# Conditioning vectors summed by halves of the model width, and the last gate's sums behind attention

## The diff under test

1. The order of the conditioning halves becomes: first halves of sh1 and sc1, second halves of both, then the rest. Only the first half of sc1 is left on TensorE; its second half goes to VectorE.
2. x is transposed and modulated by halves of the model width. Between them TensorE runs the first two of the four pieces of three chunks, ("qi", 0), ("qi", 1) and ("xl", 0), and the last two behind the second half. The pieces are loaded in that order, and `JOB_PAIR` names the PSUM pair of each job outright, so that three of them stay open.
3. The small tail projection ("kiwi", 0) now comes behind the three chunks; before, it stood behind the first. The index keys and queries, which need it, follow as before. VectorE's list from the fourth pair on is the same up to the ninth.
4. The sums of gt2, pairs 10 and 11, go from between the k and v chunks to behind the attention probabilities; their totals stand ahead of ("wo", 3), and the diagonals of gt2 wait for them.

```diff
@@ -64,9 +64,9 @@
 CHUNKS = [(w, c) for w, n in (("qi", 2), ("xl", 2), ("gl", 2), ("q", 2), ("k", 2), ("v", 2), ("wo", 4), ("pq", 4))
           for c in range(n)]
 
-ADA = [(g, half) for g in (SH1, SC1, GT1, SC2, SH2, GT2) for half in range(2)]
-
-ADA_PE = (1, 3)
+ADA = [(SH1, 0), (SC1, 0), (SH1, 1), (SC1, 1)] + [(g, half) for g in (GT1, SC2, SH2, GT2) for half in range(2)]
+
+ADA_PE = (1,)
 PAIR_PIECES = 2 * NPIECE
 _dve = [(i, n) for i in range(len(ADA)) if i not in ADA_PE for n in range(PAIR_PIECES)]
 _pe = [(i, n) for i in ADA_PE for n in range(PAIR_PIECES)]
@@ -77,27 +77,40 @@
 ADA_BEFORE = {i: _pairs[n - 2] for n, i in enumerate(_pairs) if n >= 2}
 
 
-JOBS = [("par", 0, "dve"), ("row", 0, "act"), ("row", 1, "act")] + [("zt", i, "act") for i in range(4)]
-JOBS += [("ada", 0, "dve"), ("ada", 1, "dve"), ("row", 2, "act"), ("row", 3, "act"), ("par", 1, "dve")]
-JOBS += [("ada", 2, "dve"), ("ada", 3, "dve")]
-JOBS += [("qi", 0, "act"), ("kiwi", 0, "act"), ("qi", 1, "act"), ("ada", 4, "dve"), ("xl", 0, "act")]
+JOBS = [("par", 0, "dve"), ("row", 0, "act"), ("zt", 0, "act"), ("zt", 1, "act"), ("row", 1, "act")]
+JOBS += [("ada", 0, "dve"), ("ada", 1, "dve")]
+JOBS += [("zt", 2, "act"), ("zt", 3, "act"), ("par", 1, "dve"), ("ada", 2, "dve"), ("ada", 3, "dve")]
+JOBS += [("qi", 0, "act"), ("qi", 1, "act"), ("xl", 0, "act"), ("kiwi", 0, "act"), ("ada", 4, "dve")]
 JOBS += [("kit", 0, "act"), ("qit", 0, "act"), ("qit", 1, "act"), ("ada", 5, "dve"), ("xl", 1, "act")]
 JOBS += [("lg", i, "act") for i in range(6)] + [("ada", 6, "dve")]
 JOBS += [("gl", 0, "act"), ("gl", 1, "act")] + [("gate", i, "act") for i in range(4)]
-JOBS += [("ada", 7, "dve"), ("q", 0, "act"), ("ada", 8, "dve"), ("q", 1, "act"), ("k", 0, "act"), ("ada", 9, "dve")]
-JOBS += [("k", 1, "act"), ("ada", 10, "dve"), ("v", 0, "act"), ("ada", 11, "dve")]
+JOBS += [("q", 0, "act"), ("q", 1, "act"), ("ada", 7, "dve"), ("k", 0, "act"), ("ada", 8, "dve")]
+JOBS += [("k", 1, "act"), ("ada", 9, "dve"), ("v", 0, "act")]
 JOBS += [("qt", 0, "act"), ("qt", 1, "act"), ("kt", 0, "act"), ("kt", 1, "act")]
 JOBS += [("at", 0, "dve"), ("at", 1, "dve"), ("at", 2, "dve"), ("v", 1, "act")]
 JOBS += [("pt", 0, "act"), ("pt", 1, "act"), ("pv", 0, "act"), ("pt", 2, "act"), ("pv", 1, "act"), ("pv", 2, "act")]
 JOBS += [("bc", (GT1, 0), "act"), ("bc", (GT1, 1), "act"), ("wo", 0, "dve")]
 JOBS += [("bc", (SC2, 0), "act"), ("bc", (SC2, 1), "act"), ("wo", 1, "dve")]
-JOBS += [("bc", (SH2, 0), "act"), ("bc", (SH2, 1), "act"), ("wo", 2, "dve"), ("wo", 3, "dve")]
+JOBS += [("bc", (SH2, 0), "act"), ("bc", (SH2, 1), "act"), ("wo", 2, "dve")]
+JOBS += [("ada", 10, "dve"), ("ada", 11, "dve"), ("wo", 3, "dve")]
 JOBS += [("ut", 0, "act"), ("ut", 1, "act"), ("skt", 0, "act"), ("skt", 1, "act")]
 JOBS += [("bc", (GT2, 0), "act"), ("bc", (GT2, 1), "act"), ("ut", 2, "act"), ("ut", 3, "act")]
 JOBS += [("pq", "first", "act"), ("sc", "first", "act"), ("pq", 0, "act"), ("sc", 0, "act")]
 for _c in range(1, 4):
     JOBS += [("pq", _c, "act"), ("sc", _c, "act")]
 JOB_AT = {(kind, i): n for n, (kind, i, _) in enumerate(JOBS)}
+
+
+EARLY = [("qi", 0), ("qi", 1), ("xl", 0)]
+EARLY_PAIR = {("zt", 2): 2, ("zt", 3): 2, ("par", 1): 2, ("ada", 2): 2, ("ada", 3): 2,
+              ("qi", 0): 3, ("qi", 1): 0, ("xl", 0): 1, ("kiwi", 0): 2}
+JOB_PAIR = []
+for _kind, _i, _ in JOBS:
+    JOB_PAIR.append(EARLY_PAIR.get((_kind, _i), (JOB_PAIR[-1] + 1) % 4 if JOB_PAIR else 0))
+
+
+PIECES = [(job, q) for part in range(2) for job in EARLY for q in (2 * part, 2 * part + 1)]
+PIECES += [(job, q) for job in CHUNKS if job not in EARLY for q in range(NPIECE)]
 JOB_ENG = [e for _, _, e in JOBS]
 BC_SEEN = [i for k, i, _ in JOBS if k == "bc"]
 
@@ -331,10 +344,10 @@
 
         def await_piece_used(eng, n):
 
-            if n % NPIECE == NPIECE - 1:
-                await_job(eng, CHUNKS[n // NPIECE])
+            if PIECES[n][1] == NPIECE - 1:
+                await_job(eng, PIECES[n][0])
             else:
-                eng.wait_ge(pieces_used, n - n // NPIECE + 1)
+                eng.wait_ge(pieces_used, sum(q < NPIECE - 1 for _, q in PIECES[0:n + 1]))
 
         def await_ada_used(eng, n):
 
@@ -374,21 +387,18 @@
         def _(sp_):
             for b in range(TB):
                 sp_.dma_start(xres[:, b, :], x[0, b * P:(b + 1) * P, :]).then_inc(x_landed[b], 16)
-            await_ada_used(sp_, 2 * 2 * PAIR_PIECES - ARING)
-            n = 0
-            for kind, col in CHUNKS:
+            await_ada_used(sp_, 2 * PAIR_PIECES - ARING)
+            for n, ((kind, col), q) in enumerate(PIECES):
                 w, c0 = SRC[kind]
-                for q in range(NPIECE):
-                    if n == LATE:
-                        sp_.wait_ge(z2_ready, TB)
-                    elif LATE < n < LATE + RING:
-                        sp_.wait_ge(u2_ready, TB)
-                    elif n >= RING:
-                        await_piece_used(sp_, n - RING)
-                    place, landed, _ = piece_place(n)
-                    src = w[0, q * PIECE_K * P:(q + 1) * PIECE_K * P, c0 + col * CW:c0 + (col + 1) * CW]
-                    sp_.dma_start(place, src.rearrange("(k p) n -> p k n", p=P)).then_inc(landed, 16)
-                    n += 1
+                if n == LATE:
+                    sp_.wait_ge(z2_ready, TB)
+                elif LATE < n < LATE + RING:
+                    sp_.wait_ge(u2_ready, TB)
+                elif n >= RING:
+                    await_piece_used(sp_, n - RING)
+                place, landed, _ = piece_place(n)
+                src = w[0, q * PIECE_K * P:(q + 1) * PIECE_K * P, c0 + col * CW:c0 + (col + 1) * CW]
+                sp_.dma_start(place, src.rearrange("(k p) n -> p k n", p=P)).then_inc(landed, 16)
             for b in range(TB):
                 for half in range(2):
                     sp_.wait_ge(out_ready, 2 * b + half + 1)
@@ -446,10 +456,12 @@
                     g.tensor_tensor(diag_of(vec, i), eye.to_broadcast([P, 2, 4, P]), cols.to_broadcast([P, 2, 4, P]),
                                     ALU.mult).then_inc(diag_built, 1)
 
-            await_taken(pool, ("ada", len(ADA) - 1))
+            await_taken(pool, ("ada", 9))
             await_job(pool, ("v", 1))
-            for vec in (GT1, SC2, SH2, GT2):
+            for vec in (GT1, SC2, SH2):
                 diagonals(vec)
+            await_taken(pool, ("ada", 11))
+            diagonals(GT2)
 
 
             for slot in slot_free:
@@ -513,15 +525,17 @@
                 free(s.copy(ada_row[i // 2][:, i % 2, :], bank(("row", i))[0:1, 0:CW]))
 
             keep_row(0)
-            keep_row(1)
-
-            for i in range(4):
-                b, half = i // 2, i % 2
+            def keep_z(i):
+                half, b = i // 2, i % 2
                 await_job(act, ("zt", i))
                 free(s.copy(uT[:, 8 * half:8 * half + 8, b * P:(b + 1) * P],
                             bank(("zt", i)).rearrange("p (k t) -> p k t", k=8)))
-            keep_row(2)
-            keep_row(3)
+
+            keep_z(0)
+            keep_z(1)
+            keep_row(1)
+            keep_z(2)
+            keep_z(3)
             act.dma_start(w_tail, w_in[0, :, COL_KI:D_IN].rearrange("(k p) n -> p k n", p=P)).then_inc(tail_landed, 16)
             act.dma_start(gate_w[:, 0], w_rg_a[0].rearrange("n d e -> d n e")).then_inc(gates_landed, 16)
             act.dma_start(gate_w[:, 1], w_rg_x[0].rearrange("n d e -> d n e")).then_inc(gates_landed, 16)
@@ -798,23 +811,30 @@
                 await_taken(dve, ("ada", i))
 
             channel_params(0, 0, 112)
-            for b in range(TB):
-                ada_sums(0, (b,))
+            ada_sums(0, (0,))
+            for b in range(TB):
 
                 dve.wait_ge(x_landed[b], 16)
                 normalise(b, z[:, b, :], xres[:, b, :]).then_inc(z_ready, 1)
-            ada_sums(2)
+            ada_sums(0, (1,))
             await_taken(dve, ("par", 0))
+
+            def modulate_z(half):
+
+                await_taken(dve, ("zt", 2 * half + 1))
+                for k in range(8 * half, 8 * half + 8):
+                    v.tensor_scalar(uT[:, k, :], uT[:, k, :], mod[:, SC1 * KT + k:SC1 * KT + k + 1],
+                                    mod[:, SH1 * KT + k:SH1 * KT + k + 1], ALU.mult, ALU.add).then_inc(zt_scaled, 1)
+
             ada_out(0)
             ada_out(1)
+            modulate_z(0)
+            ada_sums(2)
             channel_params(1, 112, 64)
+            ada_sums(3)
             ada_out(2)
             ada_out(3)
-
-            await_taken(dve, ("zt", 3))
-            for k in range(KT):
-                v.tensor_scalar(uT[:, k, :], uT[:, k, :], mod[:, SC1 * KT + k:SC1 * KT + k + 1],
-                                mod[:, SH1 * KT + k:SH1 * KT + k + 1], ALU.mult, ALU.add).then_inc(zt_scaled, 1)
+            modulate_z(1)
 
             await_taken(dve, ("par", 1))
 
@@ -975,13 +995,9 @@
             ada_out(7)
             ada_out(8)
             ada_sums(9)
```

(83 more changed lines are left out.)

## The computation

```python
mod = silu(c) @ w_ada + b_ada                      # (2048) @ (2048, 12288): sh1, sc1, gt1, sh2, sc2, gt2
u1  = layer_norm(x) * (1.0 + sc1) + sh1
xl, gl, q, k, v, qi, ki, wi = split(u1 @ w_in)     # 1024 columns each, but ki 64 and wi 16
y_lru = rglru_group(xl, gl, ...)                   # conv(4), gates, scan, * gelu(gl)
y_att = dsa_group(q, k, v, qi, ki, wi, ...)        # indexer scores, top 64 keys, 8 heads
mix = concatenate([y_lru, y_att]) @ w_out
x   = layer_norm(alpha * x + (1.0 + gt1) * mix) * ln1_g + ln1_b
u2  = layer_norm(x) * (1.0 + sc2) + sh2
y   = peer(u2, ...)                                # 128 gathered rows of two tables for each token
x   = layer_norm(alpha * x + (1.0 + gt2) * y) * ln2_g + ln2_b
```

## Baseline

| | us |
|---|---|
| median of 3 runs | 2075.58 (2069.37 to 2077.41) |
| the profiled execution: its time, which is also its span | 2069.4 |
| PE busy | 1427.7 (69%) |
| DVE busy | 1303.4 (63%) |
| POOL busy | 916.4 (44%) |
| DVE sums of conditioning pieces, 300 operations of L782 | 225.6, 752 ns each |
| PE rows of conditioning pieces, L1214 x128 | 65.4, 663 ns each |

### Its profile

One profiled execution on the slowest core, in us unless ns is written; L12 is line 12 of the kernel. 1 busy time (PEld: TensorE's weight loads), 2 busy tenths in 40 slices (PEclk: granted clock), 3 DMA queues, 4 the chain that ended last, 5 costly groups with the idle time before them and its releaser, 6 DMA issues.

```text
span 2069.4 us, 13188 instructions
## 1 busy us (share of the span) xinstructions
PE 1427.7 (69%) x4160; PEld 743.4 (36%) x4160; DVE 1303.4 (63%) x1904; ACT 230.6 (11%) x475; POOL 916.4 (44%) x648
## 2 busy tenths in 40 slices
PE   5799999999996899384483583571834835726636
PEld 0256885445444785131131231230311312312313
DVE  4578588752016433758658659568686586595685
ACT  0110203003003002011010010010110100100100
POOL 2211011101000213757657657664577576676671
PEclk9999999999998999796796786886877868868868
DMA  9899679973443678999999999997999999999995
GB/s 345 335 375 384 241 271 338 383 287 130 154 143 103 238 283 333 422 421 422 422 422 422 422 422 422 422 422 324 413 421 422 422 422 421 422 421 423 421 422 234
DMA packets 148922, 733.26 MB, mean 354 GB/s; under 512 B 13793, under 2 KB 16017, under 8 KB 82577
## 3 DMA queue, kind: packets, MB, share of 16 engines
q0 software_dynamic: 99840, 637.57, 75.5%
q1 hardware_dynamic: 43104, 88.09, 12.1%
q10 hardware_dynamic: 5936, 7.07, 1.0%
HBM read 730.59 MB, written 2.10 MB: 354 GB/s over the span
## 4 chain that ended last, share of the span: by engine, by line
PE 46%; DMA 24%; issue 14%; POOL 8%; DVE 6%; ACT 1%; another core or an unknown queue 0%; DVEq 0%; POOLq 0%; ACTq 0%
PE ps L1427 22%; DMA arena<-in_peer_u_dram,eidx 16%; PE ps L1179 9%; PE ps L1187 8%; POOL arena L470 7%; DVE arena L1115 4%; DMA arena<-in_w_in_dram 3%; DMA arena<-in_w_ada_dram 3%; PE ps L1214 2%; DMA arena<-in_peer_v_dram,eidx 2%; PE ps L1380 1%; DMA lru<-in_w_pq_dram 1%; PE ps L1150 1%; PE ps L1195 1%; PE ps L1396 0%
## 5 line engine op out<-in xcount | busy, mean ns | idle before, releaser
L1427 PE MATMUL ps<-arena,sm 128*128 128x512 f32 x1536 | 698.8, 618 | 549.2 <-ACT sm L722 548.5
L1115 DVE SCALAR_TENSOR_TENSOR arena<-arena,tokbuf 128x2048 f32<-128x2048 f32 x256 | 585.7, 2292 | 235.7 <-DMA arena<-in_peer_u_dram,eidx 235.3
L1427 PEld LDWEIGHTS ps<-arena,sm 128*128 128x128 f32 x1536 | 303.3, 199 | 944.6 <-issue 943.6
L470 POOL DMA_INDIRECT arena<-in_peer_u_dram,eidx x256 | 440.4, 1720 | 315.5 <-PE ps L1427 101.7
L470 POOL DMA_INDIRECT arena<-in_peer_v_dram,eidx x256 | 386.1, 1508 | 235.2 <-PE ps L1427 139.4
L782 DVE SCALAR_TENSOR_TENSOR arena<-arena,sT 128x512 f32<-128x512 f32 x300 | 225.6, 752 | 72.9 <-DMA arena<-in_w_ada_dram 63.6
L1132 DVE SCALAR_TENSOR_TENSOR lru<-arena,hk,lru 128x2048 f32<-128x2048 f32 x64 | 150.5, 2352 | 165.3 <-DMA arena<-in_peer_v_dram,eidx 164.7
L412 POOL DMA_DIRECT2D arena<-in_w_ada_dram x96 | 73.2, 764 | 355.8 <-DVE arena L782 279.2
L1179 PE MATMUL ps<-arena,uT 128*128 128x512 f32 x512 | 224.6, 598 | 4.0 <-DMA arena<-in_w_in_dram 3.0
L1179 PEld LDWEIGHTS ps<-arena,uT 128*128 128x128 f32 x512 | 96.9, 191 | 126.4 <-issue 117.3
L1187 PE MATMUL ps<-uT,arena 128*128 128x256 f32 x512 | 114.1, 386 | 1.4 <-ACT sm L573 0.9
(11 more groups left out here) (215 smaller groups left out, 810.9 us busy)
## 6 DMA issues: line engine op xcount, KB each, us to landing
arena<-in_w_ada_dram POOLq DMA_DIRECT2D x96, 1024.0 KB, 10.7
arena<-in_w_in_dram SPq DMA_DIRECT2D x48, 1024.0 KB, 12.1
arena<-in_w_out_dram SPq DMA_DIRECT2D x16, 1024.0 KB, 5.0
lru<-in_w_pq_dram SPq DMA_DIRECT2D x13, 1024.0 KB, 6.3
arena<-in_peer_u_dram,eidx POOLq DMA_INDIRECT x256, 11.5
arena<-in_peer_v_dram,eidx POOLq DMA_INDIRECT x256, 11.5
arena<-in_w_pq_dram SPq DMA_DIRECT2D x3, 1024.0 KB, 5.0
xres<-in_x_dram SPq DMA_DIRECT2D x2, 1024.0 KB, 7.2
```

Source lines behind the costliest of these rows:

```text
L470: g.indirect_dma_start(out=gathered[:, s, :], out_offset=None, in_=rows, in_offset=bass.IndirectOffsetOnAxis(ap=eidx[:, par, k:k + 1], axi ...
L1115: v.scalar_tensor_tensor(out=gathered[:, slot, :], in0=gathered[:, slot, :], scalar=1.0, in1=u2[:, b, :], op0=ALU.mult, op1=ALU.mult, accu ...
L1427: last = t.matmul(y[:, j * 512:(j + 1) * 512], diag[:, n // 4, n % 4, :], gathered[:, slot, j * 512:(j + 1) * 512], start=False, stop=Fals ...
```

## On the chip

Change in run time: +1.6%.

| | before | changed |
|---|---|---|
| median, us | 2074.7 (2069.37 to 2077.41, 4 runs) | 2106.0 (2104.47 to 2108.97, 4 runs) |
| span of the profiled execution, us | 2069.4 | 2102.7 |
| PE busy, us | 1427.7 | 1406.4 |
| DVE busy, us | 1303.4 | 1336.7 |

The ratio is 1.0163, 95% interval 1.0142 to 1.0184: some 31 us by the medians, 33 us by the two profiled spans. The time lies above the forecast range.

What follows compares the result with a forecast made beforehand. TensorE's matmuls set the pace up to the expert stage, where VectorE's conditioning sums let them start; +11 at the broadcast (front and middle included) and +3.5 for totals put 2075.6 at 2089 us, range 2074 to 2099.

Steps and rivals of the forecast that it cites:

- two waits: Two new waits on VectorE's sums, one in the front and one at attention's end, were said to decide this change.
- Behind attention: Attention's end: last conditioning load waits for 12 of 16 pieces, 38 to 40 us; broadcast moves from 512.65 to about 523.
- The modulation of the second half: Front: second half of the vectors summed on VectorE alone, 50 us, starting near 69 and ending near 124 us.
- The idle time at the transposes: Query-index transposes: TensorE arrives near 175, rotation behind pair 5's sums ends near 209; the 42 us turn into idle time.
- the forecast's way to the other side: Transposes: if the rotation did not hold TensorE, up to 28 us of early halves would survive, time about 2062 us.
- +3 us in the front: Front's net loss, with the early halves turned into idle time and the sixth pair and convolution also later: +3 us.
- The middle of the kernel: Middle: two totals leave TensorE (3.5 us) and 16 pieces leave the transfers (estimated 3 us of waits): -6.5 us.
- The two totals between the output chunks: Output projection: the two totals between output chunks add 3.5 us.
- the load chain: Behind the probabilities: 48 operations, 38 to 40 us, before the last conditioning load, plus 2 us for a diagonal.
- one end of the range: Whole kernel: forecast range 2074 to 2099 us, lower end 2074.

## Afterwards

### Why the prediction missed: two waits were found, and both were sized too small

The main cause of the slowdown, 31 us of 2075, is the order of work on VectorE and GpSimd around two places where TensorE waits for them. With the gt2 sums moved behind attention as the only change the kernel took 2093.8 us against 2071.4; with the width halves as the only change it took 2084.0 against 2071.4. The first makes about two thirds, the second one third. Behind attention, GpSimd's diagonals stood behind loads that waited for the moved sums: TensorE was idle for 22.20 us. In the front, the index rotation and the index scores stood behind VectorE's sums of the fifth and sixth pair: TensorE was idle for 26.32 us.

**Behind attention: the mechanism held, the size did not.** The forecast said that GpSimd issues the last conditioning load only when 12 of the 16 moved pieces (the sums of gt2) are summed, and that the first gate's diagonals and the broadcast wait behind that load. The trace shows this: the last load at 539.12 us, the diagonals at 539.88, the broadcast at 541.94 after 22.20 us of idle TensorE. With the diagonals built ahead of the last 12 loads, and nothing else changed, the broadcast followed attention at once and 21 us came back, 2 of them for another reason (below). The forecast gave 38 to 40 us from the last probability to the last load, by VectorE's own pace and little more; it was 47.2. In that stretch the transfers were busy at a share of 0.98:

```profile
core 0: us, PE busy (x) PEld busy (x) DVE busy (x) ACT busy (x) POOL busy (x), PEclk, DMA share, GB/s
69.00:131.00 62.00, 47.49 (x160) 28.33 (x158) 47.80 (x67) 3.31 (x3) 11.23 (x15) 0.89 1.04 380
492.00:540.00 48.00, 27.37 (x117) 16.20 (x115) 35.15 (x48) 6.20 (x8) 9.10 (x13) 0.84 0.98 361
```

These are busy times by stretch in the changed kernel (time, then each engine, granted clock, transfer share, rate). In the second VectorE is busy for 35.15 of 48 us and waits for pieces for the rest, because the output weights, the norm vectors and the sub-keys land at the same time: 7.3 MB of them beside 12.6 MB of conditioning pieces between 486 and 550 us.
**The modulation of the second half: a term mis-sized by 11 us.** The forecast put it at 124 us, by the first pieces' start near 69 and 50 us of operations. It began at 135.34. Start and operations were right (69.5 us, 47.80 us busy in the first stretch above), but the 16 pieces took 61.7 us. The transfer share there is 1.04 at 380 GB/s: 8.1 MB of projection weights and other loads come down beside 15.4 MB of conditioning pieces, and VectorE waits 0.3 to 1.4 us for each of 11 of the 16 pieces. By this reading the early halves delay the very sums that their second halves wait for; no run took the early loads away, so it is read from the trace and not tested. The 11 us stand again at the end of the tail projection (185.9 us against the forecast 175) and, nearly whole, at the transposes, which are 10.1 us later than before where the forecast had them in place.

**The idle time at the transposes: found and nearly rightly sized, but it was one of two limits.** The forecast said that the early chunk halves turn into idle time, from 175 to 209 us, since the index rotation stands behind the fifth pair's sums. TensorE did stand there from 187.6 to 218.5 us but for two short transposes, the last 26.32 us without a break. But with the rotation ahead of those sums the transposes ran 24.7 us earlier and the time stayed (2103.7 us, the ratio 1.0163 as in the changed kernel): the wait moved to the index logits, 26.89 us long. There VectorE's own list was the limit, two pairs of sums (55.7 us with their waits for pieces) and a convolution of 6.5 us between the rotation and the index scores. With the sixth pair behind the top-k selection as well the time fell to 2082.0 us and the gelu chunks (the gate input of the recurrence) started 30.2 us earlier. So the forecast's way to the other side, that up to 28 us of the early halves would survive if the rotation did not hold TensorE, falls: that was not enough, the sixth pair's sums had to go too. The forecast also gave +3 us in the front for the sixth pair and the convolution coming later. They cost nothing in the changed kernel, as VectorE was through with them 8.36 us before the index logits came; the late modulation and the clock took that place.

**The clock behind idle time: left out.** In the changed kernel the rows around the first wait read:

```profile
180.00:200.00 20.00, 8.33 (x71) 7.84 (x70) 11.73 (x33) 2.35 (x5) 1.50 (x2) 0.75 0.60 210
200.00:220.00 20.00, 1.50 (x7) 1.51 (x8) 19.11 (x31) 0.00 (x0) 4.49 (x6) 0.50 0.96 338
220.00:226.00 6.00, 6.00 (x29) 5.91 (x28) 5.75 (x8) 2.02 (x2) 1.50 (x2) 0.50 0.64 234
```

The granted clock falls to 0.50 while TensorE waits, and the first work after it runs at that level: the 16 transposes take 3.67 us where they took 1.91 before, the 16 small matmuls of a total 3.41 against 1.84, and the next chunk 30.66 us against 28.6. The transposes are 10.1 us late, the gelu chunks 15.4, and nearly all of the 5.3 us between is this. At the broadcast it costs 1.5 us more (5.14 against 3.60). The price is not the same in every execution. With the diagonals ahead of the last 12 loads, where the front is unchanged and the wait is 26.32 us too, the clock was back sooner:

```profile
220.00:226.00 6.00, 6.00 (x38) 5.87 (x38) 5.72 (x9) 2.02 (x2) 0.75 (x1) 0.76 0.64 215
```

There the total took 1.84 us and the next chunk 27.87, and from the transposes to the gelu chunks it was 42.4 us against 46.9 in the changed kernel and 41.6 before. A clock of 0.50 is the lower of the two levels that the Trainium skill gives, 1.2 against 2.4 GHz ("TensorE: Matmul & The Clock Gate", section "What's actually happening"); the nearly doubled durations of the transposes and of the total agree.

**What held.** The middle of the kernel, from the gelu chunks to attention, gains since two totals and 16 transfers leave it: forecast -6.5 us, measured -8.3 (15.4 us late at the gelu chunks, 7.1 at attention). The two totals are 3.4 us of it, and TensorE's waits for weights in the q, k and v chunks fall from 3.0 to 0.7 us. The two totals between the output chunks take 3.6 us (forecast 3.5). From the first expert rows to the end it is 1264.6 us against 1265.5.

The sum: the front at +15.4 instead of +3 (10.1 by the late modulation, 5.3 by the clock), the middle at -8.3 instead of -6.5, the load chain at 47.2 instead of 39 us. The broadcast therefore moved by 29.3 us instead of 10.4; the totals and the lower clock bring 34.2 us at the expert rows and 33.3 at the end. That the time might come out under 2074 us, one end of the range, was never near; the other end was too low by 7 us.

A last point concerns the idle time that the change itself opened. The totals of pairs 7 and 8 now stand two chunks later on TensorE, and the sums of pair 9 stand behind the total of pair 8 in VectorE's list: VectorE idles for 17.61 and 29.16 us, then for 30.36 us ahead of attention. The 16 moved pieces stood in that stretch before. With the width halves alone they still stand there, and the kernel took 2084.0 us.

### What to carry to other kernels

Work moved to a "later, idle" place must be followed through every in-order list that it feeds: here the queue that issued the loads also built what the next stage needed, so moving sums moved loads and the loads moved diagonals. Starting a consumer early gains nothing while the engine that feeds the steps after it has an unchanged list; add up that engine's list between the two sync points, at the rate at which its data land while both streams run. And a wait that vanishes from one place is not gained until the next sync point has been looked at.

### What the runs showed of the hardware

In the changed kernel one VectorE operation of 0.49 us took 10.99 us, next to GpSimd's six diagonals (timeline of VectorE; GpSimd's row, 539.88 to 551.04, is shown with the result):

```profile
540.35 10.99 DVE L793 TENSOR_SCALAR arena<-arena,sT 128x512 f32<-128x512 f32 x1 [1.52 <-DMA arena<-in_w_ada_dram]
551.37 11.77 DVE L795 SCALAR_TENSOR_TENSOR arena<-arena,sT 128x512 f32<-128x512 f32 x15
```

It ended 0.3 us behind the sixth diagonal. With the rotation moved the same operation took 11.00 us beside six diagonals, with the moved sums alone 7.30 us beside four, and with the diagonals in another place 4.15 us beside two (3.75 us); the 20 operations of that form in the kernel before took 0.61 us at most. The Trainium skill names an exclusive lock ("SBUF — State Buffer", section "SBUF: two separate sides": a VectorE operation in a two-port mode and a GpSimd operation exclude each other for a whole instruction); the durations agree, and they show the loser waiting through two, four and six instructions of the other in a row. That this operation ran in such a mode is inferred from them. The operations behind it, with two tensor inputs, were slowed less. With the moved sums alone, in VectorE's timeline and in GpSimd's, 15 of them took 14.81 us instead of 11.78 beside two diagonals, which took 4.66 us instead of 3.75:

```profile
526.10 7.30 DVE L783 TENSOR_SCALAR arena<-arena,sT 128x512 f32<-128x512 f32 x1 [1.51 <-DMA arena<-in_w_ada_dram]
533.44 14.81 DVE L785 SCALAR_TENSOR_TENSOR arena<-arena,sT 128x512 f32<-128x512 f32 x15
...
525.65 7.45 POOL L447 TENSOR_TENSOR uT<-ident,mod 128x1024 f32<-128x1024 f32 x4
533.58 4.66 POOL L447 TENSOR_TENSOR uT<-ident,mod 128x1024 f32<-128x1024 f32 x2 [0.48 <-PE ps L1344]
```

In the changed kernel the long wait cost nothing, as VectorE then waited 11.54 us for the first output chunk.
